# Stick-breaking sweep: the values product moved ahead of the triangle product, and all woven-in work of a step put in one place

### What does this kernel compute?

```python
def block(args):
    qi, start = args
    z = jnp.einsum('bhqd,bhkd->bhqk', qi, kf) * scale
    qpos = start + jnp.arange(Q_BLOCK)
    mask = kpos[None, :] < qpos[:, None]
    log_beta = jax.nn.log_sigmoid(z)
    log_one_minus = jnp.where(mask, jax.nn.log_sigmoid(-z), 0.0)
    tail = lax.cumsum(log_one_minus, axis=3, reverse=True) - log_one_minus
    w = jnp.where(mask, jnp.exp(log_beta + tail), 0.0)
    return jnp.einsum('bhqk,bhkd->bhqd', w, vf)
```

### What does the change do?

The product with the values of step t-1 moves from behind the column sums to a place ahead of the triangle. The first part of the woven work becomes empty and the second takes all of it, for TensorE, ScalarE and VectorE alike, since all three take their lists from `share`.

```diff
@@ share
         parts = []
-        for frac in (0.35, 0.65):
+        for frac in (0.0, 1.0):
             goal += total * w / whole * frac
@@ pe_sweep
             if t + 1 < hi:
                 scores(t + 1)
             tail(t)
+            if t > lo:
+                values(t - 1)
             some(n1)
             within(t)
             column_sums(t)
-            if t > lo:
-                values(t - 1)
             some(n2)
         values(hi - 1)
```

### Where does the old version spend its time?

The page is one execution under the profiler, slowest core; times in us unless marked ns, Lnnn a source line. Parts: engine busy times, 40 slices in busy tenths (PEclk is TensorE's granted clock), DMA queues, the critical chain, the costliest instruction groups (busy, mean ns, idle before and its releaser), DMA issues.

```text
span 2291.5 us, 30157 instructions; the slowest of 8 cores (2271.5 to 2291.5 us)
## 1 busy us (share of the span) xinstructions
PE 1758.6 (77%) x9032; PEld 672.0 (29%) x9032; DVE 910.0 (40%) x1452; ACT 1291.9 (56%) x1828; POOL 475.8 (21%) x399
## 2 busy tenths in 40 slices
PE   0087797778797798798077787688687599999999
PEld 0043232323232222232022222222223244444444
DVE  2045434544345443344133443433443433333333
ACT  1023456568885888898077697587672233333333
POOL 2065242423141222130111021022014200000000
PEclk9998678889997899899588898698798799999999
DMA  9811041302122411110800010020025162222203
GB/s 166 233 42 51 28 109 53 106 38 97 56 54 62 129 37 56 37 38 1 160 25 1 28 65 19 1 85 8 1 71 132 58 166 38 38 37 38 38 15 147
DMA packets 53737, 146.95 MB, mean 64 GB/s; under 512 B 5200, under 2 KB 26704, under 8 KB 46928
## 3 DMA queue, kind: packets, MB, share of 16 engines
q1 hardware_dynamic: 25936, 109.37, 14.2%
q0 software_dynamic: 27648, 35.65, 10.1%
HBM read 147.11 MB, written 32.51 MB: 78 GB/s over the span
## 4 chain that ended last, share of the span: by engine, by line
PE 59%; ACT 12%; issue 9%; DVE 8%; DMA 4%; POOL 4%; another core or an unknown queue 1%; SPq 1%; DVEq 0%; ACTq 0%; POOLq 0%
PE ps L771 10%; PE ps L782 10%; PE ps L831 6%; PE ps L1058 5%; PE ps L821 5%; PE ps L1036 4%; PE ps L1069 3%; PE ps L948 3%; PE ps L1051 2%; ACT s_PR L1160 2%; ACT s_AM L1236 2%; DMA s_PR<-w_xo 2%; PE ps L1080 2%; PE ps L1002 2%; PE ps L937 2%
## 5 line engine op out<-in xcount | busy, mean ns | idle before, releaser
L1547 DVE CAST s_AM<-ps 128x512 bf16<-128x512 f32 (+3 forms) x304 | 197.1, 648 | 472.3 <-PE ps L1069 470.9
L1230 ACT ACTIVATE s_AM<-s_AM 128x1024 bf16<-128x1024 f32 (+2 forms) x320 | 315.3, 985 | 0.4
L1225 ACT ACTIVATE s_AM<-ps 128x1024 f32<-128x1024 f32 (+3 forms) x256 | 241.1, 942 | 112.5 <-PE ps L1036 55.5
L1236 ACT ACTIVATE s_AM<-ps 128x1024 bf16<-128x1024 f32 (+3 forms) x256 | 240.7, 940 | 104.9 <-PE ps L1058 98.8
L1300 DVE TENSOR_TENSOR s_PR<-ps,s_PR 128x512 f32<-128x512 f32 x256 | 176.3, 691 | 285.6 <-PE ps L782 257.8
L782 PE MATMUL ps<-s_AM,s_KV 128*128 128x512 bf16 x1024 | 222.3, 379 | 14.5 <-ACT s_KV L1138 14.5
L1136 ACT ACTIVATE s_PR<-ps 128x512 f32<-128x512 f32 x128 | 76.4, 597 | 269.3 <-PE ps L771 269.0
L771 PE MATMUL ps<-s_KV,s_AM 128*128 128x512 bf16 x1024 | 225.0, 382 | 1.7 <-DVEq L1290 1.7
L1058 PE MATMUL ps<-s_AM,s_negU 128*128 128x512 bf16 (+3 forms) x640 | 200.5, 398 | 0.5 <-ACT s_AM L1230 0.3
L831 PE MATMUL ps<-s_PR 128*128 128x512 bf16 x672 | 185.9, 390 | 14.8 <-DVE s_PR L1402 8.5
L727 POOL TENSOR_SCALAR s_PR<-s_PR,s_st 128x1024 bf16<-128x1024 f32 x32 | 91.0, 2844 | 471.2 <-ACT s_st L1164 471.2
(11 more groups left out here) (131 smaller groups left out, 2276.5 us busy)
## 6 DMA issues: line engine op xcount, KB each, us to landing
s_PR<-wscr SPq DMA_DIRECT2D x33, 1024.0 KB, 5.7
s_PR<-xv SPq DMA_DIRECT2D x48, 512.0 KB, 4.4
out<-s_PR SPq DMA_DIRECT2D x32, 512.0 KB, 2.7
s_AM<-w_up POOLq DMA_DIRECT2D x16, 512.0 KB, 7.4
s_AM<-w_down POOLq DMA_DIRECT2D x16, 512.0 KB, 7.0
s_PR<-out SPq DMA_DIRECT2D x16, 512.0 KB, 17.5
s_KV<-w_in POOLq DMA_DIRECT2D x6, 1024.0 KB, 31.6
wscr<-s_KV SPq DMA_DIRECT2D x6, 1024.0 KB, 21.6
```

Of the source, the lines that this page charges most:

```text
L1225: act.activation(out=Ebuf[t % 2][:, :, cs], in_=zwide(t, cs), func=AF.Exp, **kw).then_inc(sm['a_E'], 1)
L1230: act.activation(out=Lb[t % 2][:, :, cs], in_=Ebuf[t % 2][:, :, cs], func=AF.Ln, bias=1.0).then_inc(sm['a_L'], 1)
L1236: act.activation(out=wT[t % 2][:, :, cs], in_=zwide(t, cs), func=AF.Exp, **kw).then_inc(sm['a_w'], 1)
L1547: dve.tensor_copy(out=CSb[t % 2][:, cs], in_=bank(5)[:, cs]).then_inc(sm['a_cs'], 1)
```

### How fast was the old version?

| quantity | value |
|---|---|
| time, median of 3 | 2281.89 us |
| time of the profiled execution | 2293.35 us |
| its span on the slowest core | 2291.5 us |
| TensorE busy | 1758.6 us (77%) |
| ScalarE busy | 1291.9 us (56%) |
| VectorE busy | 910.0 us (40%) |
| mean granted TensorE clock, that core | 0.887 |
| TensorE busy, 1300 to 1600 us | 235.26 us, clock 0.88 |
| ScalarE busy, 1300 to 1600 us | 233.37 us |

### What was predicted before the run?

TensorE was taken to decide most of the time, with ScalarE nearly level in the sweeps. Terms of +22, -29 and +15 us summed to +8 us, or no change: 2290 us, range 2235 to 2350 us.

### Did it help?

Slower: a run takes 1.8% more time than it did.

The change makes the kernel slower: 2329.76 us (median of 4) against 2290.71 us for the kernel before in the same runs, a ratio of 1.0176 with a 95% interval of 1.0095 to 1.0257. Without the one execution of each kernel in which one die ran at a lower clock, they took 2324.48, 2325.89 and 2333.64 us against 2281.68, 2281.89 and 2299.53 us; all ratios here leave such executions out, and in the last experiment that leaves two of the new kernel and no interval. The loss is clear of noise; whether it is over 2% the interval leaves open.

What follows compares the result with a forecast made beforehand.

Steps and rivals of the forecast that it cites:

- The cost of the shape: TensorE in the sweeps: a shape entered and left twice a step, about 316 steps of 0.07 us, +22 us.
- The wait at the scores: TensorE's 58.1 us wait for ScalarE's last pass (L1036) halves, as first-part jobs no longer precede that pass: -29 us.
- The waits of woven work for its banks: Woven cross-attention scores (L971) waiting for ScalarE to empty a bank, 38.8 us, grow by about 15 us.
- The waits at the triangle: ScalarE's wait in the sweeps for the triangle (L1058), read as 127.0 us; given no term in the sum.
- The slower rival of the forecast: Sweeps: bank waits double, half of 58.1 us not gained, 40 us waits added: about 2345 us; 0.22 for over 2% slower.

Runs made afterwards that it cites:

- the last experiment: Against the kernel after, the column sums moved between the values and the triangle, woven work still in one piece; 2302.29 and 2304.41 us.

### Why was the prediction right, and where its terms were off?

The forecast was no change, 2290 us in a range of 2235 to 2350 us. The measured 2329.76 us, 1.8% slower (0.95 to 2.57%), lies inside the range, but the sum of the forecast was +8 us and the sweeps, the loops over the steps, lost 43 us. The sum had three terms, +22 for a change of array shape, -29 for the scores and +15 us for the banks of the woven work (the matmuls of other products put between those of a step). They came out at +38.9, -20.7 and +33.0 us, all three slower than forecast; it was the width of the range, and not errors that cancel, that kept the time inside it.

*The main cause.* The move of the values adds a fifth change of array shape to each step of the sweep. Column sums and values use the array as two halves of 64 columns and stood side by side; now each stands alone between matmuls of another shape. With only this move, and the woven work split as before, the kernel took 2337.58 us against 2281.22 us, more than the whole change loses. With nothing moved ahead, but one woven matmul put between column sums and values, it lost 42 us. With the whole change but the column sums put next to the values again, it took 2302.29 and 2304.41 us, some 24 us less than the whole change. In the sweeps, what short gaps between matmuls (under 0.3 us) hold beyond their columns grew by 38.9 us from the kernel before to the kernel after; the part of it at changes of shape grew from 137.8 to 182.1 us.

*The cost of the shape, forecast +22 us.* The mechanism was right, and this is the term that was mis-sized. I took 0.07 us, the difference between leaving the pair (0.31 us) and staying in it (0.24 us). But the 0.24 us holds a cost of its own: a full matmul follows another after 0.216 us, and a pair that stands alone is left after 0.336 us, not 0.31 us. Around the loop before, the five gaps that are touched, from start to start, are 0.309, 0.216, 0.309, 0.237 and 0.312 us, together 1.38 us; after, 0.306, 0.336, 0.309, 0.336 and 0.216 us, together 1.50 us. That is 0.12 us in a step, by estimate 35 us in the 288 steps that hold all these products and 38 us in 316, and the short gaps grew by 38.9 us.

*The wait at the scores, forecast -29 us.* Right in its sign and nearly in size: TensorE's waits at the scores fell by 20.7 us. With only the work put in one piece they fell by 18.5 us; with only the values moved they rose by 8.1 us. So this gain belongs to the one piece. The reason given was that jobs of ScalarE no longer stand ahead of its last pass. The runs speak for another, that the triangle comes earlier: with the column sums put ahead of the triangle in the kernel after, and ScalarE's jobs left where they are, these waits rose from 60.0 to 83.0 us. No run moves ScalarE's jobs alone, so the share of each is not shown.

*The waits of woven work for its banks, forecast +15 us.* Right in kind, but forecast at half its size and in the wrong place. Waits at woven jobs grew by 33.0 us, and by 31.4 us with the one piece alone, while with only the values moved they stayed within 1.1 us. But the row that I named, the cross-attention scores waiting for ScalarE, went from 38.8 to 39.4 us; the growth is spread over many kinds of jobs, each by a few us.

*What the sum left out.* The two parts of the change are not additive: alone they cost 56 and 23 us, together some 40 us. With the work in one piece and the values left behind, TensorE stands at the triangle for 32.7 us, because ScalarE has not yet made its input; moved ahead, the values fill that gap, and the wait is 2.6 us. With the work split, woven matmuls fill it already, and the values there only delay the triangle and ScalarE's last pass. So with the values ahead the one piece is the better of the two forms (sweeps of 1481.6 against 1493.4 us), and with the values behind it is the worse (1460.8 against 1438.4 us). The lower level of the clock, for which the sum had no term, gave back 5.5 us.

*The waits at the triangle.* The forecast began from 127.0 us in which ScalarE waits for the triangle product. One wait of 48.0 us among them is TensorE's own wait for a DMA, so 79.0 us belong to the sweep's order. No term of the sum was worked out from this row.

*The slower rival of the forecast,* 2345 us by doubled bank waits and no gain at the scores, came nearer to the time than the forecast did, but not by its way: waits at woven jobs grew by 33.0 on 185.8 us, not to double, and the scores did gain.

Left open is why the lower level of the clock, 1.2 GHz, costs less in the one-piece kernels (77.9 to 86.1 us, against 90.6 to 93.2 us in the others). The granted clock shows it, and no run here isolates what sets it.

### What carries over to other kernels?

Keep matmuls that use the same part of the array next to each other: around a loop, count the changes of shape, and price each by what it adds to the measured distance between two starts (about 0.11 us here). When something is moved to fill one engine's gap, check first that there is a gap at that place, and that the moved work doesn't stand ahead of what the other engine waits for. Price such a move by the sum of start-to-start gaps around the whole loop, old and new, and not by the difference between two of them.

### What did the runs show of the hardware?

In the kernels before and after, a change between full array, half rows and half columns put the next start 0.306 to 0.312 us after a matmul of 512 columns at full clock, against 0.216 us inside the full shape. A pair of half-column matmuls that stood alone was left after 0.336 us; of two pairs in a row, the second started 0.237 us after the first and was left after 0.312 us. Over all seven kernels a change of shape held about 0.11 us beyond the columns. The kernels in one piece were slower than the kernel before and still had the higher clock: they were granted 0.902 to 0.911 (values behind) and 0.904 to 0.907 (values ahead), the kernel before 0.887 to 0.899.
